# One block for the first layer's expert queries, routing and first expert pass, with the far tokens' dots on GpSimd and ScalarE

## What was changed

Queries, scores and the first expert pass become one block of 72 chunks (8 of queries, 64 of peer_u). The scores are computed per pair of heads beside the queries, from a ring of three query chunks. Routing follows a fixed table: near group 1 and the far group (0) during chunks 3 to 11, the other three groups up to chunk 46. The 32 pairs of quads are spread over the last 26 chunks in place of 22. The far rows of peer_u are asked for from chunk 11 on, and their 64 dots are spread evenly over chunks 14 to 70: GpSimd multiplies a row by the tokens' rows, and ScalarE sums the product one chunk later. VectorE has no far dot any more.

```diff
-        total = NKEY // 2
+        Q = PH
+        total = Q + NKEY // 2
+        src = [q_src[k] for k in range(Q)] + [u_src[k] for k in range(NKEY // 2)] + [v_src[k] for k in range(RAW)]
...
-        H = 42
+        H = Q + 38
...
-        part_place = [n * H // parts for n in range(parts)]
-        room_for_pairs = total - 4 - H
-        pair_place = [H + j * room_for_pairs // pairs for j in range(pairs)]
+        in_order = [1, 0, 2, 3, 4]
+        pair_place = [H + j * (total - 4 - H) // pairs for j in range(pairs)]
...
+        routing = {3: [("far", 0), ("near", 1, 0)], 5: [("far", 1), ("near", 1, 1)], 6: [("sums", 1)],
+                   7: [("far", 2), ("locate", 1)], 8: [("pick", 1)], 9: [("far", 3), ("sums", 0)], 10: [("locate", 0)],
+                   11: [("pick", 0)]}
...
-        fetched_from = part_place[2 * 4 - 3] + 1
-        early = 10
-        dot_place = [20 + 2 * s if s < early else H + (s - early) * (total - H) // (FAR_PICKS - early) for s in range(FAR_PICKS)]
-        dots_at = lambda k: [s for s in range(FAR_PICKS) if dot_place[s] == k]
-        fetch_place = [fetched_from] * FAR_ROWS + dot_place[:-FAR_ROWS]
-        fetches_at = lambda k: [s for s in range(FAR_PICKS) if fetch_place[s] == k]
+        fetched_from, first_dot = 11, 14
+        dot_place = [first_dot + s * (total - 1 - first_dot) // FAR_PICKS for s in range(FAR_PICKS)]
+        multiplied_at = lambda k: [s for s in range(FAR_PICKS) if dot_place[s] == k]
+        dots_at = lambda k: [s for s in range(FAR_PICKS) if dot_place[s] + 1 == k]
...
-            def dot(dve, s):
-                Far.landing(dve, s)
-                dve.scalar_tensor_tensor(Far.row(s), Far.row(s), 1.0, Far.h_rows, ALU.mult, ALU.mult,
-                                         accum_out=Far.acts[:, s:s + 1]).then_inc(Far.dotted.sem, 1)
+            def multiply(pool, s):
+                Far.landing(pool, s)
+                pool.tensor_tensor(Far.row(s), Far.row(s), Far.h_rows, ALU.mult).then_inc(Far.multiplied.sem, 1)
+
+            def dot(act, s):
+                act.wait_ge(Far.multiplied.sem, Far.multiplied.base + s + 1)
+                act.activation(Far.row(s), Far.row(s), ACT.Copy, accum_out=Far.acts[:, s:s + 1]).then_inc(Far.dotted.sem, 1)
...
+                        if k == fetched_from:
+                            for s in range(FAR_ROWS):
+                                far.fetch(pool, s, self.a["peer_u_far"])
+                        for s in multiplied_at(k):
+                            if s and s - 1 + FAR_ROWS < FAR_PICKS:
+                                far.fetch(pool, s - 1 + FAR_ROWS, self.a["peer_u_far"])
+                            far.multiply(pool, s)
...
+                    def beside_queries(k, b):
+                        if (k, b) == (1, 0):
+                            far_rows()
+                        if b == 0 and k and k % 2 == 0 and k <= Q:
+                            scores(k // 2 - 1)
```

More of the change, by code:

```diff
@@ L419, in ready, with turned_all @@
                     eng.wait_ge(lo_done.sem, lo_done.base + k + 1)
+            def turned_all(eng):
+                eng.wait_ge(turned.sem, turned.base + DK)
             def close():
@@ L683, in peer @@
             h_lo = self.tensor(f"h_lo_p{layer}", [P, DK, span.width], F32R, ctx)
[L684 to L705, removed]
+            self.expert_acts(layer, span, h_hi, h_lo, wq, u, sub, v, ring, far)
             ctx.close()
@@ L719, in far_tensors @@
             landed = [self.counter(f"far_row_landed{r}") for r in range(FAR_ROWS)]
-            indexed, dotted, weighed, summed, gelued = (
-                self.counter(n) for n in ("far_indexed", "far_dotted", "far_weighed", "far_summed", "far_gelu"))
+            indexed, multiplied, dotted, weighed, summed, gelued = (
+                self.counter(n) for n in ("far_indexed", "far_multiplied", "far_dotted", "far_weighed", "far_summed", "far_gelu"))
             def row(n):
@@ L767, in close @@
                     r.base += 16 * len(range(n, 2 * FAR_PICKS, FAR_ROWS))
-                for s, n in ((Far.indexed, 1), (Far.dotted, FAR_PICKS), (Far.weighed, 1), (Far.summed, FAR_PICKS), (Far.gelued, 1)):
+                for s, n in ((Far.indexed, 1), (Far.multiplied, FAR_PICKS), (Far.dotted, FAR_PICKS), (Far.weighed, 1), (Far.summed, FAR_PICKS), (Far.gelued, 1)):
                     s.base += n
         return Far
[L772 to L842, removed]
@@ L844, in router @@
-    def router(self, ctx, layer, sub, best, picks, located, U=GROUP):
+    def router(self, ctx, layer, sub, best, picks, located, U=GROUP, order=None, first=None):
         s2 = self.tensor(f"scores_less_8{layer}", [P, 4, NKEY], ctx=ctx)
@@ L852, in router @@
         idxf = self.tensor(f"idxf{layer}", [P, 2, U, TOPK], ctx=ctx)
+        kept = lambda group: first if first and group == 0 else (vals, idx, idxf)
+        place = lambda group: order.index(group) if order else group
         cand = self.tensor(f"cand{layer}", [P, U, CANDS], ctx=ctx)
@@ L876, in halves @@
             sets = []
+            vals, idx, _ = kept(group)
             for n in members:
@@ L885, in sums @@
             ch = self.dve
+            vals, idx, idxf = kept(group)
             ch.after(dve, ch.n)
@@ L919, in look_up @@
         def look_up(eng, group):
-            eng.wait_ge(located.sem, located.base + group + 1)
+            idxf = kept(group)[2]
+            eng.wait_ge(located.sem, located.base + place(group) + 1)
             by_unit = hot[:].rearrange("p (v s) c -> p v s c", s=TOPK)
@@ L1220, in gate_first, with expert_acts @@
         dve.wait_ge(gated.sem, gated.base + 2)
-    def expert_acts(self, layer, h_hi, h_lo, u_src, sub, v_src, ring, far):
+    def expert_acts(self, layer, span, h_hi, h_lo, q_src, u_src, sub, v_src, ring, far):
         c = self.counter
@@ L1251, in expert_acts @@
-        fetch_place = [fetched_from] * FAR_ROWS + dot_place[:-FAR_ROWS]
-        fetches_at = lambda k: [s for s in range(FAR_PICKS) if fetch_place[s] == k]
+        later = 12
+        steps = [(g, step) for g in in_order[2:] for step in range(4)]
+        routing = {3: [("far", 0), ("near", 1, 0)], 5: [("far", 1), ("near", 1, 1)], 6: [("sums", 1)],
+                   7: [("far", 2), ("locate", 1)], 8: [("pick", 1)], 9: [("far", 3), ("sums", 0)], 10: [("locate", 0)],
+                   11: [("pick", 0)]}
@@ new lines, in expert_acts @@
+        for n, (g, step) in enumerate(steps):
+            now = routing.setdefault(later + n * (H - later) // len(steps), [])
+            if step == 1 and g != in_order[2]:
+                now.append(("pick", in_order[in_order.index(g) - 1]))
+            now.append((("near", g, step), ("near", g, step), ("sums", g), ("locate", g))[step])
+            if step == 1 and g != in_order[2]:
+                now.reverse()
+        pairs_at = lambda k: [j for j in range(pairs) if pair_place[j] == k]
@@ L1262, in expert_acts @@
         g_stored = [c(f"gates_stored{r}") for r in range(2)]
+        keys_sem, scored, scored_out, far_made, far_turned, far_out = (
+            c(n) for n in ("keys_landed", "scores_done", "scores_out", "h_far_made", "far_turned", "far_rows_made"))
         pairs_ahead = 2
@@ L1276, in expert_acts @@
             quad_bank = self.banks(f"quad{layer}", ctx, QBANKS)
+            hots = t("hots", [P, 2 * OHS * QUAD * P])
+            xn = hots[:, 0:span.n * D].rearrange("p (n d) -> p n d", d=D)
+            keys = hots[:, OHS * QUAD * P:].rearrange("p (h k) -> p h k", k=NKEY)
+            QT = 3
+            qT = hots[:, 0:QT * 2 * KEYS].rearrange("p (n a t) -> p n a t", n=QT, a=2)
+            twice = far.row(0).rearrange("p (d a t) -> p d a t", d=DK, a=2)
+            norm = self.norm_parts(f"p{layer}", 3 + layer, h_hi, h_lo, span, ctx, bank + quad_bank, xn=xn, squared=True)
+            far_kept = turned[:].rearrange("p n w -> p (n w)")[:, 0:3 * 2 * GROUP * TOPK].rearrange("p (n a u s) -> p n a u s", n=3, a=2, u=GROUP)
+            far_kept = (far_kept[:, 0], far_kept[:, 1].bitcast(U32), far_kept[:, 2])
             qbank = [quad_bank[n][:, 0:W] for n in range(3)]
-            halves, sums, locate, look_up, pick, spare = self.router(ctx, layer, sub, best, picks, located)
+            halves, sums, locate, look_up, pick, spare = self.router(ctx, layer, sub, best, picks, located, order=in_order, first=far_kept)
             gt = sub[:].rearrange("p (r i t) -> p r i t", r=2, t=GT)
-            oh1 = t("hot1", [P, OHS, QUAD, P])
-            oh2 = t("hot2", [P, OHS, QUAD, P])
+            oh1, oh2 = (hots[:, n * OHS * QUAD * P:(n + 1) * OHS * QUAD * P].rearrange("p (o q k) -> p o q k", o=OHS, q=QUAD)
+                        for n in range(2))
             spare = spare[:].rearrange("p s c -> p (s c)").rearrange("p (n r k) -> p n r k", n=4, k=P)
@@ L1315, in acts_and_gates_but_last @@
                         sp.dma_start(first_gates[:, 0:last, :], gates[0:last, :, 0:4, :].rearrange("c p i t -> p c (i t)")).then_inc(first_in.sem, 16)
```

(145 more changed lines are left out.)

6 lines of the change are left out of this document (2 added, 4 removed).

## The computation

```python
def peer_channel_mixer(h, w_q, sub_keys, u, v):
    ...
    q = (hf @ w_q).astype(jnp.float32).reshape(n_tok, PEER_HEADS, 2, PEER_HALF)
    sub = jnp.einsum('thpc,hpkc->thpk', q, sub_keys.astype(jnp.float32))
    top_s, top_i = lax.top_k(sub, PEER_TOPK)
    ...
    best_s, best_pos = lax.top_k(cand_s, PEER_TOPK)
    expert_idx = jnp.take_along_axis(cand_i, best_pos, axis=-1)
    gates = jax.nn.softmax(best_s, axis=-1)
    ...
        act = jnp.einsum('cd,ced->ce', xb, u[idx], preferred_element_type=jnp.float32)
        a = (g * jax.nn.gelu(act, approximate=False)).astype(xb.dtype)
        return jnp.einsum('ce,ced->cd', a, v[idx])
```

## The kernel as it stood

| | before |
|---|---|
| median of three runs | 1977.51 us |
| the profiled execution's own time | 1991.95 us |
| its span (slowest core, core 5) | 1990.2 us |
| TensorE busy | 1352.8 us (68%) |
| VectorE busy | 1380.6 us (69%) |
| ScalarE busy | 661.9 us (33%) |
| GpSimd busy | 630.0 us (32%) |
| moved by DMA | 479.21 MB, mean 241 GB/s |

### Its profile

The page is one execution under the profiler, slowest core; times in us unless marked ns, Lnnn a source line. Parts: engine busy times, 40 slices in busy tenths (PEclk is TensorE's granted clock), DMA queues, the critical chain, the costliest instruction groups (busy, mean ns, idle before and its releaser), DMA issues. The chain is left out here.

```text
span 1990.2 us, 23555 instructions; the slowest of 8 cores (1925.8 to 1990.2 us)
## 1 busy us (share of the span) xinstructions
PE 1352.8 (68%) x9146; PEld 1270.2 (64%) x9146; DVE 1380.6 (69%) x2435; ACT 661.9 (33%) x866; POOL 630.0 (32%) x505
## 2 busy tenths in 40 slices
PE   5998999999976875599898989887788100000003
PEld 5996999999976875599898979565568000000002
DVE  2354367699876774576667767666964889887777
ACT  4233343344655652233333333443451100000002
POOL 0000003234243443223433333000021576666661
PEclk9888988889988888799999989998877555555556
DMA  6224446778788979799999998323616999999993
GB/s 212 88 82 148 149 154 194 241 248 256 227 238 264 284 263 290 242 307 318 320 313 310 316 312 297 114 97 124 214 56 205 339 324 320 324 322 327 321 327 143
DMA packets 127807, 479.21 MB, mean 241 GB/s; under 512 B 12880, under 2 KB 47312, under 8 KB 101840
## 3 DMA queue, kind: packets, MB, share of 16 engines
q1 hardware_dynamic: 66128, 242.80, 37.2%
q0 software_dynamic: 61568, 234.91, 36.1%
HBM read 443.59 MB, written 34.08 MB: 240 GB/s over the span
## 5 line engine op out<-in xcount | busy, mean ns | idle before, releaser
L265 DVE TENSOR_TENSOR w_lo<-raw,w_hi 128x2048 fp32r<-128x2048 f32 x136 | 313.2, 2303 | 219.7 <-ACT w_hi L257 180.0
L257 ACT ACTIVATE w_hi<-raw 128x2048 fp32r<-128x2048 f32 x136 | 259.6, 1909 | 245.1 <-DMA raw<-in_peer_v 154.0
L289 PE MATMUL acc_pu<-h_hi_p,w_lo 128*128 128x256 f32 x1024 | 305.3, 298 | 0.0
L410 PE MATMUL acc_e<-ident,xn_e 128*128 128x128 f32 x32 | 7.2, 417 | 423.8 <-DVE xn_e L392 423.8
L410 PEld LDWEIGHTS acc_e<-ident,xn_e 128*128 128x128 f32 x32 | 6.5, 226 | 424.9 <-DVE xn_e L392 424.9
L287 PE MATMUL acc_pu<-h_hi_p,w_hi 128*128 128x256 f32 x688 | 208.6, 303 | 52.0 <-DVE w_lo L265 50.4
L287 PE MATMUL y<-a_hi,w_hi 128*128 128x256 f32 x688 | 201.9, 294 | 49.6 <-DVE w_lo L265 31.6
L735 POOL DMA_INDIRECT far_expert_row<-in_peer_v,far_index x64 | 136.2, 2129 | 282.9 <-DVE x_rest L763 240.7
L289 PEld LDWEIGHTS acc_pu<-h_hi_p,w_lo 128*128 128x128 f32 x1024 | 215.6, 211 | 0.0
L288 PE MATMUL acc_pu<-h_lo_p,w_hi 128*128 128x256 f32 x688 | 205.3, 298 | 0.0
L288 PE MATMUL y<-a_lo,w_hi 128*128 128x256 f32 x688 | 200.1, 291 | 0.0
(11 more groups left out here) (412 smaller groups left out, 3682.5 us busy)
## 6 DMA issues: line engine op xcount, KB each, us to landing
raw<-in_peer_u SPq DMA_DIRECT2D x64, 1024.0 KB, 7.4
raw<-in_peer_v SPq DMA_DIRECT2D x64, 1024.0 KB, 20.0
raw<-in_peer_wq SPq DMA_DIRECT2D x16, 1024.0 KB, 5.9
expert_acts<-acts_ring POOLq DMA_DIRECT2D x64, 256.0 KB, 7.0
expert_gates<-sub POOLq DMA_DIRECT2D x8, 2048.0 KB, 16.3
sub<-expert_acts SPq DMA_DIRECT2D x15, 1024.0 KB, 21.1
a_gate<-expert_gates SPq DMA_DIRECT2D x15, 1024.0 KB, 29.3
raw<-in_a_w_in SPq DMA_DIRECT2D x12, 1024.0 KB, 6.1
```

Source lines behind the costliest of these rows:

```text
L257: act.activation(self.hi(k), self.raw[:, c % RAW, :], ACT.Copy).then_inc(self.hi_ready, 1)
L265: eng.tensor_tensor(self.lo(k), self.raw[:, c % RAW, :], self.hi(k).bitcast(F32), ALU.subtract).then_inc(self.lo_of[c][0], 1)
L289: return pe.matmul(out, llo, rhi, start=False, stop=last)
L410: last = pe.transpose(bank[k][:, m * P:(m + 1) * P], xn[:, at + m, k * P:(k + 1) * P], self.ident[:])
```

## Forecast, written ahead of the run

TensorE was taken to pace the routing stretch and a chain of waits the last 22 chunks. 70 us idle plus 3 for barriers, less 20 holes, 5 packed routing and 6 clock, gave 42 us: 1935 us, range 1905 to 1963.

## Timing with the edit

New time over old: 0.9944, so faster.

The changed kernel took 1969.57 us (median of 20 runs) against 1980.43 us for the kernel before (20 runs). That is 11 us faster, and the ratio is 0.9944, with a 95% interval of 0.9921 to 0.9967. The single times are medians of all runs of a kernel, while runs in which one die was slowed at a lower granted clock are left out of every ratio here. So 11 us of the predicted 42 came.

The account below looks back on a forecast made before the run.

Parts of the forecast that it names:

- a chain of waits, not an engine, paced the last 22 chunks: Last 22 chunks: TensorE busy only 199.5 of 270 us, no engine fuller; VectorE's 76.0 us row waits cost TensorE 68.6 us.
- the engine the dots moved to: Late stretch: landing waits go from VectorE to GpSimd, far dots there are halved; at most 70 idle us come back.
- Some 20 us of holes left in the last 26 chunks: Last 26 chunks: TensorE needs about 8.6 us a chunk, other engines come close, so in-order queues leave some 20 us idle.
- 5 us for packed routing: Routing stretch: routing two groups within nine chunks costs about 5 us.
- 2.2 us a multiply: GpSimd's far-row multiply excludes VectorE: estimated 2.2 us of shared time each, against 1.2 us for the dot replaced.
- the strongest way to the other side: Every stretch: VectorE's w_lo stands behind GpSimd's 64 multiplies and packed routing, TensorE idles in routing too; kernel 1990 us.
- 3 us for the barriers: Around the scores: the barriers there give back perhaps 3 us.
- 6 us lost to a lower clock on a busier TensorE: Whole kernel: a busier TensorE is granted a lower clock, which takes 6 us from the gain.

## Afterwards

### Why the prediction was wrong

**The main cause.** The change moves 26 more of the 64 far rows into the routing stretch. That pays in the late stretch (262.4 to 222.3 us, for four chunks more) and is nearly all given back in the routing stretch (254.0 to 280.4 us, for four chunks fewer). With only 10 rows early and everything else as changed, the routing stretch took 240.9 us, 39.5 less. What costs there is the rows' arithmetic and not their transfer: with the rows still fetched and summed, but the GpSimd multiply left out, the stretch took 244.4 us. With no multiply but the dots back on VectorE it took 276.9. The multiply holds up VectorE, which routes there and makes the weights' low parts: a low part that starts beside one takes 4.48 in place of 2.29 us. That this is the main path from GpSimd to TensorE is argued from the waits, as no run separated it from GpSimd's fuller queue.

**That a chain of waits, not an engine, paced the last 22 chunks: right.** VectorE stood before rows that had not landed, with the low parts behind. Between 560 and 800 us on the slowest core of each kernel, TensorE's wait for them fell from 68.6 to 8.1 us.

**That this was owed to the engine the dots moved to: wrong in part.** With the even spread but the dots back on VectorE the late stretch took 216.7 us, with them on GpSimd and ScalarE 222.3. With 54 rows late it took 281.5 us on VectorE and 314.9 on GpSimd. The number of rows in the stretch made the gain. The move to GpSimd made none, and with many rows late it cost 33 us.

**Some 20 us of holes left in the last 26 chunks: too much.** The stretch was put at 26 chunks of 8.6 us of TensorE work and 20 us of holes, 244 us, and took 222.3. Of the 22 us between, 8 are holes: TensorE was idle 12 us. The other 14 are its own work, 210.5 us or 8.1 a chunk, done at a granted clock of 0.96 where the forecast was read from rows at 0.88.

**The routing stretch, with 5 us for packed routing as its only cost: the step that failed.** Four chunks less and 5 us more would have made 235 us; it took 280.4. The exclusion of the multiply and VectorE's two-input instructions had been read from the trace, and its 2.2 us a multiply was right for a low part that starts beside one (4.48 less 2.29). But it was charged only to the last chunks. The routing stretch has 36 of the 64 multiplies, and VectorE was busy 209 of 250 us there already. That the multiplies might hold up VectorE in this stretch too was named as the strongest way to the other side, and then given no term in the sum. Leaving all multiplies out took 36 us off the stretch, 1 us for each of the 36 there. For packed routing, put at 5 us, 11 us are left by subtraction: the stretch with 10 early rows, 240.9 us, less 38 chunks at 6.05.

**ScalarE's part: missed.** Its sums wait in order for the multiplies, with the stores of activations and the high parts behind. Leaving the sums out alone took 13 us off the routing stretch (267.7 us). The same queues end late: the gap between the two passes grew from 18.7 to 25.6 us, and was 18.9 without the sums and 16.4 with the dots on VectorE.

**3 us for the barriers: not to be had everywhere.** On two cores the query stretch fell from 74.2 to 69.0 us; on the other six it took 76.0 to 76.6 us at a lower granted clock, and the mean did not move.

**6 us lost to a lower clock on a busier TensorE: not as put.** In the late stretch TensorE was busier (95% of the stretch in place of 76%) and its granted clock was higher, 0.96 in place of 0.88. In the routing stretch the clock differed between cores (0.82 and 0.95 in the same window) without a difference in products done, as TensorE did not set the pace. In the query stretch the six cores at 0.81 to 0.82 took 7.5 us longer than the two at 1.00. In the run with ten early rows on GpSimd all eight were at 1.00, so this is not shown to be the change's.

The terms add up only roughly. On the means of the cores 45 us more in the routing stretch, 22 less in the late one, 7 more in the gap and 3 for barriers that gave nothing, less the 6 set aside for the clock, are 27 us; between the 42 us forecast and the 11 measured lie 31. The forecast was read from one core, and the stretches are those of one execution.

The Trainium skill (Perfetto Trace Analysis, "Optimizing Scalar/DVE Operations") warns that offloading between VectorE and GpSimd might not help, since they share an SBUF port. The runs agree: at the same chunks the sum up to the end of the second pass was 1009.1 us with the dots on VectorE and 1031.5 on GpSimd and ScalarE. Of the whole kernel this is less sure, as the ratios to the kernel before, 0.9915 (0.9872 to 0.9959) and 0.9944 (0.9921 to 0.9967), overlap.

### What to carry to other kernels

When work is spread evenly over a pass, cost it in each stretch that it enters, not only in the one that it leaves: a stretch in which TensorE was busy 99% of the time lost 40 us to rows that took 60 us of TensorE's stalls out of another. Work handed from VectorE to GpSimd is not off VectorE when it reads two tensors from SBUF (on-chip memory) beside two-input VectorE instructions. Where they meet, its whole length is added to VectorE's queue (2.2 us here); over the routing stretch of one core it came to 0.65 us a low part. And an engine that takes a sum over from another should not stand in order before it with the weight splits behind.

### What was not expected of the hardware

Short one-input instructions of VectorE are held up by the GpSimd multiply too. This is the timeline of core 1 of the changed kernel:

```profile
404.79 3.59 POOL L726 TENSOR_TENSOR far_expert_row<-far_expert_row,x_rest 128x1024 f32<-128x1024 f32 x1
...
403.84 2.29 DVE L265 TENSOR_TENSOR w_lo<-raw,w_hi_pu 128x2048 fp32r<-128x2048 f32 x1
406.04 2.39 DVE L822 TENSOR_SCALAR pos<-pos 128x64 uint32<-128x64 uint32 x1
408.35 0.18 DVE L823 TENSOR_SCALAR pos<-pos 128x64 uint32<-128x64 uint32 x1
```

The shift of 64 elements took 2.39 us and its twin behind it 0.18. The multiply, 3.59 in place of 2.35 us, had itself begun inside the w_lo and ended 2.25 us after it, so busy times of GpSimd hold waits as well. The means of MAX8 and FIND_INDEX8 showed nothing of the kind: between 340 and 500 us on core 1 FIND_INDEX8 took 280 ns (128 x 128) in both kernels, and MAX8 273 to 275 ns.

The same program had another granted clock on cores in the same stretch. Between 180 and 250 us of the changed kernel it was 1.00, the upper of its two levels (2.4 GHz), on cores 0 and 1 (the query stretch took 69.0 us) and 0.81 to 0.82 on the other six (76.0 to 76.6), all with TensorE busy 69.9 or 70.0 us of 70. Cores 2 and 3 are on the same die as cores 0 and 1. In the run with ten early rows on GpSimd all eight cores were at 1.00 there and took 69.0 to 69.3 us. So this difference is not the kernel's alone; what decides it stays open.
